# First norm's modulation by quarters of the features, first two units in two-chunk parts, low weight parts last

### What is the reference?

```python
c_act = jax.nn.silu(c)                                  # c: (1, 1024)
mod = (c_act @ mod_w[i] + mod_b[i]).reshape(B, 3, 3, D) # per layer: 3 sublayers x (shift, scale, gate) x 1024
h = rms_norm(x, norm_g[i, 0]) * (1.0 + scale[:, 0]) + shift[:, 0]
x = x + 0.5 * gate[:, 0] * ((silu(h @ w_gate) * (h @ w_up)) @ w_down)   # w_gate, w_up: (1024, 2816)
...
```

### What does the change do?

The modulation's columns are read and made in quarters: 256 columns of shift and the same 256 of scale, one 1 MB piece each with all eight chunks of `c`. Behind each quarter the two chunks that it serves are made. The pieces come as (shift quarter, scale quarter, weights) four times, with weights q0 chunks 0-3, q1 chunks 0-3, q0 chunks 4-7, q1 chunks 4-7. Three of the four weight pieces are worked in two parts of two chunks, with a quarter between. In these parts TensorE waits for the high parts alone at first, and takes the products with `wlo` last. The conversion of the fourth weight piece, planned by the last `feature_part`, stands behind the first `gateup_out` in the list; the `ensure(2)` is gone.

```diff
@@ -152,7 +152,7 @@
         self.convert_low()
         c = pc["c"] = self.n_conv % CONV
         self.n_conv += 1
-        hi = self.ev("act", "w_hi")
+        hi = pc["w_hi"] = self.ev("act", "w_hi")
         self.add("conv_hi", slot=pc["slot"], n=pc["n"], c=c, landed=pc["landed"], conv_free=self.conv_free[c])
         pc["w_lo"] = self.raw_free[pc["slot"]] = ("w_lo", self.count.get("w_lo", 0) + 1)
 
@@ -249,7 +249,7 @@
         self.used(pc, ("piece", self.count.get("piece", 0) + len(parts)))
         for n, ks in enumerate(parts):
             tok = self.ev("pe", "piece")
-            self.add("feature", src="x", b0=b0, b1=b1, k0=k0, n=4, nk=NC, ks=ks, c=pc["c"], w_lo=pc["w_lo"],
+            self.add("feature", src="x", b0=b0, b1=b1, k0=k0, n=4, nk=NC, ks=ks, c=pc["c"], w_hi=pc["w_hi"], w_lo=pc["w_lo"],
                      need=[self.need_x(k0 + kk) for kk in range(4)], bank_free=bank_free)
             if n < len(between):
                 between[n]()
@@ -299,9 +299,22 @@
             self.used(pc, tok)
         self.run_turns(True)
         row = self.ev("act", "mod_row")
-        self.add("mod_row", bank=bank, mod_mm=tok, row_free=self.mod_row_free)
+        self.add("mod_row", bank=bank, mod_mm=tok, row_free=self.mod_row_free, n=512)
         self.free[bank] = row
         self.mod_turns.append(lambda: self.mod_turn(i, u, bank, row))
+
+    def mod_half(self, u, half, bank):
+
+        bank_free = self.free[bank]
+        pc = self.take(0)
+        tok = self.ev("pe", "mod_mm")
+        self.add("mod_half", bank=bank, slot=pc["slot"], landed=pc["landed"], bank_free=bank_free)
+        self.used(pc, tok)
+        self.run_turns(True)
+        row = self.ev("act", "mod_row")
+        self.add("mod_row", bank=bank, mod_mm=tok, row_free=self.mod_row_free, n=256)
+        self.free[bank] = row
+        self.mod_turns.append(lambda: self.mod_turn(0, u, bank, row, half=half))
 
     def mod_on_vector(self, units, after, places=(0, 1), accs=(0, 1, 2), age=None):
 
@@ -327,7 +340,7 @@
             self.acc_turns.append([age or (2 if self.in_down else 1),
                                    lambda: self.mod_turn(i, u, (G3 if self.in_down else D3) - u % 2, tok, acc)])
 
-    def mod_turn(self, i, u, bank, row, acc=None):
+    def mod_turn(self, i, u, bank, row, acc=None, half=None):
         bank_free = self.free[bank]
         turned = self.ev("pe", "mod_turned")
         if acc in (0, 1, 2):
@@ -343,13 +356,13 @@
             self.free[bank] = tok
             return
         col = self.ev("dve", "mod_col") if acc is None else None
-        s = self.add("mod_turn", acc=acc, i=i, u=u, bank=bank, bank_free=bank_free, mod_row=row, mod_turned=turned, mod_col=col,
+        s = self.add("mod_turn", acc=acc, ms=range(4) if half is None else range(2 * half, 2 * half + 2), i=i, u=u, bank=bank, bank_free=bank_free, mod_row=row, mod_turned=turned, mod_col=col,
                      shift_read=self.shift_read.get(u // 2))
         tok = s["mod_bias"] = self.ev("dve", "mod_col")
         self.free[bank] = col or tok
         if kind:
             tok = self.ev("dve", "mod_col")
-        self.mod_ready[(i, sub, kind, u % 2)] = tok
+        self.mod_ready[(i, sub, kind, u % 2) if half is None else (kind, 2 * (u % 2) + half)] = tok
 
     def rows_load(self, what, after, **kw):
 
@@ -768,24 +781,35 @@
             for h in range(2):
                 stats = self.statistics(t, h, "rms", stats)
             scaled.append(self.scale(t, "rms", self.root(t, stats, "rms")))
-        self.mod_unit(0, 0, D3, 0)
+        def quarter(n):
+            self.mod_half(n // 2, n % 2, D3)
+            self.mod_half(2 + n // 2, n % 2, D2)
+            self.run_turns(True)
+
+        def chunks(n):
+            self.x_chunks(range(2 * n, 2 * n + 2), toks, "mod",
+                          lambda m: dict(s=0, shift=self.mod_ready[0, n], scale=self.mod_ready[1, n]))
+
+        def next_quarter(n):
+            quarter(n)
+            chunks(n)
+
+        two = (range(0, 2), range(2, 4))
+        self.mod_half(0, 0, D3)
         toks = self.x_turn("xs", scaled)
-        self.mod_unit(0, 2, D2, 0)
+        self.mod_half(2, 0, D2)
         self.run_turns(True)
         self.ensure(1)
         banks = [self.next_pair() for _ in range(2)]
-        self.x_chunks(range(4), toks, "mod", lambda m: self.modulation(0, 0, m))
-        self.feature_part(*banks[0], 0, 1)
-        self.mod_unit(0, 1, D3, 1)
-        self.feature_part(*banks[1], 0, 1, (range(0, 2), (2,), (3,)),
-                          (lambda: self.mod_unit(0, 3, D2, 1), lambda: self.run_turns(True)))
-        self.x_chunks(range(4, 7), toks, "mod", lambda m: self.modulation(0, 0, m))
-        self.ensure(2)
-        self.x_chunks((7,), toks, "mod", lambda m: self.modulation(0, 0, m))
+        chunks(0)
+        self.feature_part(*banks[0], 0, 1, two, (lambda: next_quarter(1),))
+        self.feature_part(*banks[1], 0, 1, two, (lambda: quarter(2),))
+        chunks(2)
+        done = self.feature_part(*banks[0], 4, 1, two, (lambda: next_quarter(3),))
         for n in range(2):
             self.rows_load("gate_rows", self.x_split[7][1], n=n)
-        for q in range(2):
-            self.gateup_out(q, *banks[q], self.feature_part(*banks[q], 4))
+        self.gateup_out(0, *banks[0], done)
+        self.gateup_out(1, *banks[1], self.feature_part(*banks[1], 4))
 
     def fox_begin(self):
         self.barrier()
@@ -1274,11 +1298,14 @@
                 for w, c in ((a["ffn_w_gate"][0, 0], 0), (a["ffn_w_up"][0, 0], 256)):
                     yield (4, 512), c, c + 256, self.view(w, k0, k0 + 4, 256 * q, 256 * q + 256)
 
-            for m, q, k0 in ((0, None, 0), (2, 0, 0), (1, 1, 0), (3, 0, 4), (None, 1, 4)):
-                if m is not None:
-                    self.piece_unit(a["mod_w"][0], 512 * m, kind="m")
-                if q is not None:
-                    self.piece("w", list(half(q, k0)))
+            def quarter(u, n):
+                c = 512 * u + 256 * n
+                self.piece("m", [((8, 256), 0, 256, self.view(a["mod_w"][0], 0, 8, c, c + 256))])
+
+            for n, (q, k0) in enumerate(((0, 0), (1, 0), (0, 4), (1, 4))):
+                for u in (n // 2, 2 + n // 2):
+                    quarter(u, n % 2)
+                self.piece("w", list(half(q, k0)))
         elif k == "norm" and s["m"]:
             self.piece_unit(a["mod_w"][s["m"][0]], 512 * s["m"][1], kind="m")
         elif k == "mod":
@@ -1665,24 +1692,38 @@
                     ah, al = acts[s["src"]]
                     for t in s["bank_free"]:
                         q.wait_ge(t)
-                    q.wait_ge(s["w_lo"])
                     vh, vl = weights(s["c"], s["n"], 512)
 
                     def place(m):
                         return ps[:, s["b0"] if m < 2 else s["b1"], (m % 2) * T:(m % 2 + 1) * T]
 
-                    for kk in s["ks"]:
-                        kc = s["k0"] + kk
-                        q.wait_ge(s["need"][kk][0])
-                        for m in range(4):
-                            w, v = vh[:, kk, m * P:(m + 1) * P], vl[:, kk, m * P:(m + 1) * P]
-                            mm(place(m), w, ah[:, kc, :], kc == 0 and m % 2 == 0, False)
-                            mm(place(m), v, ah[:, kc, :], False, False)
-                    for kk in s["ks"]:
-                        kc = s["k0"] + kk
-                        q.wait_ge(s["need"][kk][1])
-                        for m in range(4):
-                            ins = mm(place(m), vh[:, kk, m * P:(m + 1) * P], al[:, kc, :], False, kc == s["nk"] - 1)
+                    if s["w_hi"]:
+                        q.wait_ge(s["w_hi"])
+                        for n, part in enumerate((ah, al)):
+                            for kk in s["ks"]:
+                                q.wait_ge(s["need"][kk][n])
+                                for m in range(4):
+                                    mm(place(m), vh[:, kk, m * P:(m + 1) * P], part[:, s["k0"] + kk, :],
+                                       s["k0"] + kk == 0 and n == 0 and m % 2 == 0, False)
+                        q.wait_ge(s["w_lo"])
+                        for kk in s["ks"]:
+                            for m in range(4):
+                                ins = mm(place(m), vl[:, kk, m * P:(m + 1) * P], ah[:, s["k0"] + kk, :], False,
+                                         s["k0"] + kk == s["nk"] - 1)
+                    else:
+                        q.wait_ge(s["w_lo"])
+                        for kk in s["ks"]:
+                            kc = s["k0"] + kk
+                            q.wait_ge(s["need"][kk][0])
+                            for m in range(4):
+                                w, v = vh[:, kk, m * P:(m + 1) * P], vl[:, kk, m * P:(m + 1) * P]
+                                mm(place(m), w, ah[:, kc, :], kc == 0 and m % 2 == 0, False)
+                                mm(place(m), v, ah[:, kc, :], False, False)
+                        for kk in s["ks"]:
```

(28 more changed lines are left out.)

### What did one profiled run look like?

One profiled execution on the slowest core, in us unless ns is written; L12 is line 12 of the kernel. 1 busy time (PEld: TensorE's weight loads), 2 busy tenths in 40 slices (PEclk: granted clock), 3 DMA queues, 4 the chain that ended last, 5 costly groups with the idle time before them and its releaser, 6 DMA issues.

```text
span 2199.0 us, 33138 instructions
## 1 busy us (share of the span) xinstructions
PE 2133.3 (97%) x14096; PEld 1877.1 (85%) x14096; DVE 1477.3 (67%) x1944; ACT 1100.7 (50%) x1243; POOL 157.2 (7%) x193
## 2 busy tenths in 40 slices
PE   6999998999999999999999999999999999999998
PEld 5998765998899878877799888897998878988996
DVE  4677676777777685656655455578786756677874
ACT  4443565443444355666544346644554456444552
POOL 0311110111011100000000011100000111000000
PEclk9999998999999999999999999999999999999999
DMA  9977672977787864443455564435655554446551
GB/s 347 313 263 266 253 255 74 309 271 275 255 280 257 283 238 161 153 145 138 142 189 190 183 224 166 172 134 174 198 186 191 198 200 154 143 145 214 189 181 50
DMA packets 275443, 448.46 MB, mean 204 GB/s; under 512 B 12016, under 2 KB 172064, under 8 KB 275040
## 3 DMA queue, kind: packets, MB, share of 16 engines
q1 hardware_dynamic: 256288, 376.64, 50.8%
q0 software_dynamic: 18720, 68.59, 8.8%
q10 hardware_dynamic: 288, 1.11, 0.1%
HBM read 445.24 MB, written 1.06 MB: 203 GB/s over the span
## 4 chain that ended last, share of the span: by engine, by line
PE 85%; DVE 6%; ACT 4%; DMA 2%; issue 2%; SPq 0%; ACTq 0%; DVEq 0%
PE ps L1647 83%; ACT whi L1873 2%; DVE wlo L2091 2%; DMA xs<-in_mod_w 1%; DMA raw<-in_ffn_w_up 1%; PE ps L1839 1%; PE ps L1805 1%; ACT L1873 1%; ACT xhi L1873 0%; PE ps L1795 0%; DVE nbuf L2199 0%; ACT S L1873 0%; SPq L1636 0%; DVE mrow L2121 0%; DVE xs L2121 0%
## 5 line engine op out<-in xcount | busy, mean ns | idle before, releaser
L2091 DVE TENSOR_TENSOR wlo<-raw,whi 128x2048 fp32r<-128x2048 f32 (+1 forms) x339 | 769.1, 2274 | 353.3 <-ACT whi L1873 352.7
L1873 ACT ACTIVATE whi<-raw 128x2048 fp32r<-128x2048 f32 (+1 forms) x339 | 640.4, 1895 | 350.4 <-PE ps L1647 329.5
L1647 PE MATMUL ps<-xhi,whi 128*128 128x256 f32 x2632 | 647.5, 286 | 7.6 <-DVE wlo L2091 5.1
L1647 PE MATMUL ps<-xhi,wlo 128*128 128x256 f32 x2632 | 641.1, 284 | 0.0
L1647 PEld LDWEIGHTS ps<-xhi,whi 128*128 128x128 f32 x2632 | 506.0, 192 | 12.6 <-issue 7.3
L1647 PEld LDWEIGHTS ps<-xhi,wlo 128*128 128x128 f32 x2632 | 506.2, 192 | 2.3 <-issue 2.0
L1647 PE MATMUL ps<-xlo,whi 128*128 128x256 f32 x2632 | 344.3, 283 | 0.1
L1647 PEld LDWEIGHTS ps<-xlo,whi 128*128 128x128 f32 x2632 | 327.6, 192 | 0.5 <-DVE xlo L2205 0.3
L1647 PE MATMUL ps<-whi,xhi 128*128 128x512 f32 x736 | 300.5, 408 | 13.4 <-DVE wlo L2091 10.5
L1647 PE MATMUL ps<-wlo,xhi 128*128 128x512 f32 x736 | 290.3, 394 | 0.0
L1647 PE MATMUL ps<-whi,hhi 128*128 128x512 f32 x528 | 210.1, 398 | 0.0
(11 more groups left out here) (237 smaller groups left out, 1953.4 us busy)
## 6 DMA issues: line engine op xcount, KB each, us to landing
raw<-in_w_in SPq DMA_DIRECT2D x52, 1024.0 KB, 4.9
raw<-in_ffn_w_gate SPq DMA_DIRECT2D x88, 512.0 KB, 4.6
raw<-in_ffn_w_up SPq DMA_DIRECT2D x88, 512.0 KB, 6.1
raw<-in_ffn_w_down SPq DMA_DIRECT2D x44, 1024.0 KB, 4.9
raw<-in_w_up SPq DMA_DIRECT2D x88, 512.0 KB, 4.8
xs<-in_mod_w POOLq DMA_DIRECT2D x54, 512.0 KB, 6.5
raw<-in_dil_w_in SPq DMA_DIRECT2D x48, 512.0 KB, 4.4
nbuf<-in_mod_w POOLq DMA_DIRECT2D x46, 512.0 KB, 5.5
```

Of the source, the lines that this page charges most:

```text
L1647: return nc.tensor.matmul(o, lhs, rhs, start=start, stop=stop, skip_group_check=True)
L1873: return nc.scalar.activation(o, i, func, **kw)
L2091: V.tensor_tensor(wlo[:, s["c"], 0:s["n"]], raw[:, s["slot"], 0:s["n"]], whi[:, s["c"], 0:s["n"]].bitcast(F32), ALU.subtract).then_inc(sem ...
```

### How long did it take before?

| | before |
|---|---|
| median of 3 runs | 2200.16 us (2195.59 to 2201.02) |
| the profiled execution | 2200.3 us, span 2199.0 us |
| TensorE busy | 2133.3 us, 97% |
| VectorE busy | 1477.3 us, 67% |
| ScalarE busy | 1100.7 us, 50% |
| TensorE busy, 20 to 30 us | 5.43 us, granted clock 0.66 |
| TensorE busy, 40 to 50 us | 8.42 us, granted clock 1.00 |
| TensorE busy, 50 to 60 us | 9.87 us, granted clock 1.00 |
| GB/s moved, 20 to 40 us | 375 and 363 |

### What was expected?

TensorE bounds the kernel from 52 us on; from 18.85 us, 23.0 + 3.2 + 5.8 + 6.1 + 3.4 + 4.2 = 45.7 ends the fourth piece at 64.6 against 57.57, 7 us later: 2207 us, range 2199 to 2212.

### Faster or slower?

Slower: a run takes 0.67% more time than it did.

The changed kernel takes 2212.51 us (median of 5 runs, 2208.44 to 2219.8) against 2200.16 us (median of 5 runs, where the table before says 3; 2195.59 to 2201.02): slower, with a ratio of 1.0067 (95% interval 1.0056 to 1.0077). Forecast were 2207 us and a range of 2199 to 2212.

A forecast was written before the change was run, and what follows sets the result against it.

The forecast's parts named there:

- That TensorE bounds the kernel and that time lost in the stage passes on one for one: TensorE bounds from 52 us on; its gain or loss up to the fourth weight piece's end passes fully to the end.
- The first feature matmul at 18.85 us instead of 25.23: Start of the stage: three 1 MB transfers needed instead of five, only high parts; TensorE starts about 6.4 us earlier.
- The first part (chunks 0 and 1 of the first weight piece) waits for its low parts and runs at the low clock: First feature part: waiting on VectorE's low parts and low clock cost about 3 us over the 2.9 of 24 matmuls.
- The quarters, 5.8 us of matmuls and waits of 2.4, 1.3 and 2.4 behind them: Between parts: three modulation quarters, 1.92 us each, 5.8 instead of 3.8; TensorE then waits for row, turn, columns and chunks.
- About 3 us for the third piece's conversion behind chunks 4 and 5, and 0.5 for its low part: Ahead of the third weight piece: conversion behind chunks 4 and 5 in ScalarE's order, 1.0 + 1.9, plus 0.5 low part.
- 4.2 us for the fourth piece's conversion behind the gate: Ahead of the fourth weight piece: conversion of 1.9 behind the first unit's gate and hidden steps; TensorE waits about 4.2 us.
- The matmuls of the four weight pieces: 192 at 0.12 us, 23.0 us: From the first feature matmul to the fourth piece's end: 192 matmuls counted as 23.0 us of the 45.7 sum.
- the fourth piece end at 64.6 us: End of the fourth weight piece: 18.85 + 45.7 = 64.6 us against 57.57 before, 7 us later.

### Why was the prediction wrong?

The main cause of the measured 12.35 us is that the change plans weight conversions too late for ScalarE, which works its list in order: the third weight piece's behind two chunks that wait for TensorE's last read, and the fourth's behind the first gate and hidden step, which wait for TensorE's last matmul of that unit. TensorE stood for 2.96 and 3.87 us, and behind the second wait it worked at a granted clock of 0.50. With both conversions planned earlier, everything else as changed, the stage up to the end of the fourth weight piece, which had ended 16.4 us late, ended 6.8 us late, and the kernel took 2205.1 us instead of 2212.51. The kernel before, with only the conversions from the fourth piece on put behind the gate, took 2207.45 us against 2198.82. In the Trainium skill, Perfetto Trace Analysis, section "Tensor Engine Instruction (MATMUL, LD_WEIGHTS)", it is said that the scalar and vector engines are strict FIFOs. The trace agrees: ScalarE was idle for 3.14 us ahead of the gate while the conversion behind it could have run.

The prediction had both of these waits in its sum. What it lacked was what they do to the matmuls behind them. Step by step:

- **That TensorE bounds the kernel and that time lost in the stage passes on one for one.** Up to 300 us it held: 16.3 us. At the end of the profiled pair 12.2 were left, because this execution of the kernel before had more low clock between 330 and 400 us (0.90) than the changed one in the same work (0.97). Of six other variants that were run, two got 4.2 and 2.6 us back against the same execution and four got nothing back, so nothing shows it to be a gain of the change.
- **The first feature matmul at 18.85 us instead of 25.23.** Measured 20.73, a gain of 4.5 and not 6.4. The turns of `x` took 3.68 us instead of 2.42, the second modulation piece 1.34 instead of 1.07, and the first transfer landed 0.75 us later in this execution (10.67 against 9.92). In another kernel with the same first steps it was 18.71, so the step itself was sound.
- **The first part (chunks 0 and 1 of the first weight piece) waits for its low parts and runs at the low clock.** About right: 6.54 us from the first matmul to the first quarter, where 6.1 were in the sum.
- **The quarters, 5.8 us of matmuls and waits of 2.4, 1.3 and 2.4 behind them.** About right. The matmuls took 1.93 us for each pair of pieces (52.27 to 54.2 for one). From the end of the third pair, 54.2, to the next feature matmul, 56.88, passed 2.7 us.
- **About 3 us for the third piece's conversion behind chunks 4 and 5, and 0.5 for its low part.** Measured 2.96 and less than 0.2.
- **4.2 us for the fourth piece's conversion behind the gate.** Measured 3.87.
- **The matmuls of the four weight pieces: 192 at 0.12 us, 23.0 us.** This is the step that failed. The sum counted the low clock only in the first part. It came back behind the waits: 0.83 on average in 30 to 40 us, 0.66 in 57 to 62, 0.50 in 65.5 to 69. The 168 matmuls behind the first part took about 27.5 us where 20.2 were counted. With the waits filled by matmuls nobody reads, in the same order, the granted clock was 1.00 from 30 us to the end of the stage, the 168 took about 22.0 us (the fourth piece 5.85 instead of 8.38), the stage ended 5.3 us earlier and the kernel took 2209.04 us. The Trainium skill, TensorE: Matmul & The Clock Gate, section "What's actually happening", says that the clock is set by how busy the engine has been recently. The trace agrees: 0.50 to 0.86 in 57 to 72 us with the waits idle, 1.00 with them filled.

The failed step is thus that matmuls were priced at the full clock while the same sum put 17 us of waits between them. The forecast had the fourth piece end at 64.6 us. Corrected by the later start (1.9) and the clock (5.3) that is 71.8; the end was at 73.93. Of the 2.1 us left, 0.4 are the first part. About 1.6 are read from the rows of the kernel with filled waits: three parts that begin with freshly written chunks took 3.4 to 3.5 us for 24 matmuls even at the full clock, where 2.9 were counted, because TensorE waits briefly inside them for the low halves of chunks or weights. Then the later stretch happened to give 4 us back, so that the time missed the range by half a microsecond only, while the stage missed its forecast by 9.3 us.

Taking the products with the low weight parts last is not a cause: with that undone the stage ended 2.1 us later still, and the kernel took 2217.74 us. With both conversions early 4.6 to 6.8 us of the stage stay lost. They are put down to the quarters, which no run took back alone (up to 0.8 us of them is the fifth piece's conversion, still behind the gate): each pair needs the chain of matmul, turn, row, turn, columns and chunks while TensorE has nothing ahead, and three pairs cost 5.8 us of matmuls behind the first feature part where two units cost 3.8.

### What carries over to other kernels?

When work is split finer and moved earlier, write down for every in-order engine which step now stands at the head of its list while a step that another engine needs stands behind it: here two conversions of 1.9 us, moved ahead by one planned line each, were worth 9.6 us of the stage. Price a wait of TensorE together with the clock behind it, not alone. Where waits stay in a stage, read the granted clock of the windows behind them before summing matmuls at full speed.

### What did the hardware show that was not expected?

The low clock didn't come only directly behind the longest wait. In the changed kernel the granted clock was 0.66 in 57 to 62 us, although TensorE had been working there after waits of 2.96, 0.54 and 1.33 us. With the third piece's conversion early and its wait down to 0.80 us and the same waits of 0.53 and 1.33 behind it, it was 1.00 from 40 to 70 us.

The start of the kernel varies from execution to execution. The same first steps started the first feature matmul at 18.71 us in one kernel and at 20.73 in another, with the first transfer landing at 9.91 and 10.67 us and the turns of `x` taking 2.69 and 3.68 us. The granted clock in the rows of 10 to 20 us is 1.00 in both, so that these are low-clock stretches is only read from durations: the first modulation piece took 1.93 us, a later one about 0.96. What decides how long the turns take stays open: begun at 12.27 us in one kernel they took 3.57 us, begun at 12.29 in another 2.79.
